# Strassen's seven products for three of the four batches of an FFN down projection

## The edit

For batches 0 to 2 a slab's 256 output rows, the batch's 12 hidden blocks and two of the three token groups are taken as a 2x2 by 2x2 block product and computed with seven products instead of eight (Strassen). The pair is the first and second group on even cores, and the second and third on odd cores, where the two are now 371 wide each. The group that is left (`REST`) is computed as before.

- Sums of activations, once a batch: T7, T4 and T3 on VectorE, T6 and T1 on GpSimd, 6 blocks of up to 384 columns each, bf16. They stand in the two up-projection slabs that are worked off ahead.
- Sums of weights, for every slab, all on GpSimd: W1 (128x1536 elements), W2 (two differences, 128x1536 in one instruction) and W3 (128x768), bf16. Each has one buffer, so W1 of the next slab waits for the product M5 of this one, W2 for M6 and W3 for M1.
- Seven products of 6 matmuls each into seven PSUM banks. VectorE adds them to `xT` by six instructions of two tiles each (`comb`).
- The scale and the shift of the previous LayerNorm are applied to the pair's columns of `xT` ahead of that, by 32 ScalarE activations a layer (`pre`) during batch 0.
- The space reserved for GpSimd's DMA descriptors is set to 4096 to make room for the sums.

```diff
-Geo = collections.namedtuple("Geo", "H NM NP NT BASE XB GRP XLD KG")
+Geo = collections.namedtuple("Geo", "H NM NP NT BASE XB GRP XLD KG PAIR REST")
...
+        mid = (512 + nt) // 2
+        g0 = [(128, 512), (512, mid), (mid, nt)]
         g1 = [(256, 512)] + g0[1:]
-        return Geo(h, nm, h + nm, nt, 128, 0, [g0, g1], g0 + [(0, 128)], [[(0, 512)] + g0[1:], [(128, 512)] + g0[1:]])
+        return Geo(h, nm, h + nm, nt, 128, 0, [g0, g1], g0 + [(0, 128)], [[(0, 512)] + g0[1:], [(128, 512)] + g0[1:]], (1, 2), 0)
     g = [(256, 640), (640, 1024), (1024, nt)]
-    return Geo(h, nm, h + nm, nt, 256, 248, [g, g], g, [g, g])
+    return Geo(h, nm, h + nm, nt, 256, 248, [g, g], g, [g, g], (0, 1), 2)
...
+KB = 6
+FREE = (14, 10, 14)
+PRODUCTS = (("M3", 2), ("M2", 3), ("M4", 1), ("M5", 0), ("M7", 4), ("M6", 5), ("M1", 6))
...
+    def token_sums(l, b, part):
+        for name in part:
+            step("tsum", l=l, b=b, j=name)
+
+    def weight_sums(l, b, i, names):
+        for name in names:
+            step("wsum", l=l, b=b, u=i, j=name, slab=Slab(dn_first(l, b) + i, (dn_first(l, b) + i) % NSLOT, 6, 256))
+
+    def dn_first(l, b):
+        return next(n for n, sl in enumerate(slabs) if sl[0] == ("dn", l, b, 0))
+
+    def down_block(l, b, i):
+        sl = get(("dn", l, b, i))
+        for name, bank in PRODUCTS:
+            key = ("sm", l, b, i, name)
+            step("smm", key=key, l=l, b=b, u=i, j=name, slab=sl, bank=bank, free=bank_free.get(bank))
+            if name == "M2":
+                step("comb", l=l, b=b, u=i, j="off1")
+            elif name == "M4":
+                step("comb", l=l, b=b, u=i, j="dg1")
+            elif name == "M5":
+                step("comb", l=l, b=b, u=i, j="off2")
+                step("comb", l=l, b=b, u=i, j="dg2")
+                if i < 7:
+                    weight_sums(l, b, i + 1, ["W1"])
+            elif name == "M6":
+                step("comb", l=l, b=b, u=i, j="dg3")
+                if i < 7:
+                    weight_sums(l, b, i + 1, ["W2"])
+            elif name == "M1":
+                step("comb", l=l, b=b, u=i, j="dg4")
+                if i < 7:
+                    weight_sums(l, b, i + 1, ["W3"])
+        for bank, last in ((2, "dg1"), (3, "dg2"), (1, "off2"), (0, "dg2"), (4, "dg3"), (5, "dg3"), (6, "dg4")):
+            bank_free[bank] = (K.vev, (last, l, b, i))
+        gi = geo.REST
+        lo, hi = GRP[l][gi]
+        for mi, bank in ((0, 7), (1, 0)):
+            m = 2 * i + mi
+            key = ("dn", l, b, m, gi)
+            step("dn", key=key, slab=sl, mcol=mi, lo=lo, hi=hi, bank=bank, free=bank_free.get(bank), l=l, b=b, t=m, gi=gi)
+            bank_free[bank] = (K.vev, key)
+            slab_done[sl.slot] = (K.tile, key)
+            tick()
+        release()
...
+                if b == 0:
+                    for c in range(2 * (p - jj), 2 * (p - jj) + 2):
+                        for gi in geo.PAIR:
+                            step("pre", l=l, j=c, gi=gi)
             if b < 3:
                 sample_ffn(l, b)
             else:
                 defer(8, lambda: sample_ffn(l, 3))
             ahead = 0
             if b < 3:
+                token_sums(l, b, ["T6", "T1"])
                 for p in range(2):
                     sl = get(("up", l, PR0[b + 1] + p))
                     for gi in range(3):
                         up(l, b + 1, p, sl, gi)
+                        if p == 0:
+                            token_sums(l, b, (["T7"], ["T4"], ["T3"])[gi])
+                        elif gi == 0:
+                            weight_sums(l, b, 0, ["W1", "W2", "W3"])
                     release()
                 ahead = 2
                 for i in range(8):
-                    sl = get(("dn", l, b, i))
-                    for mi in range(2):
-                        m = 2 * i + mi
-                        for gi, (lo, hi) in enumerate(G):
-                            key = ("dn", l, b, m, gi)
-                            tile("dn", key, sl, mi, lo, hi, (K.vev, key), l=l, b=b, t=m, gi=gi)
-                            tick()
-                    release()
+                    down_block(l, b, i)
...
+    def skew(self, l, i, off):
+
+        (lo0, hi0), (lo1, _) = self.pair(l)
+        at = 2 * i * XW + (lo1 if off else lo0) - self.geo.BASE
+        return bass.AP(self.M.xT[:, :, :].tensor, at, [[NCH * XW, 128], [XW + (lo0 - lo1 if off else lo1 - lo0), 2], [1, hi0 - lo0]])
...
+    def w1(self, b):
+        return self.M.H[:, FREE[b]:FREE[b] + 2, :].rearrange("p c n -> p (c n)")[:, 0:2 * KB * 128].rearrange("p (k c) -> p k c", k=KB)
+
+    def w2(self):
+        return self.M.rstd[:, :, :].bitcast(BF16).rearrange("p h (k c) -> p h k c", k=KB)
+
+    def w3(self):
+        return self.M.rden[:, :].bitcast(BF16)[:, 0:KB * 128].rearrange("p (k c) -> p k c", k=KB)
...
+        elif s.kind == "smm":
+            b, i, sl = s.b, s.u, s.slab
+            (lo0, hi0), (lo1, hi1) = core.pair(l)
+            n = hi0 - lo0
+            if s.free is not None:
+                w.wait_ge(*s.free)
+            for k in range(KB):
+                k1, k2 = SLOTS[b][k], SLOTS[b][KB + k]
+                if s.j == "M3":
+                    w.wait_ge(*core.slab_ready(sl, k))
+                    w.wait_ge(K.vev, ("T3", l, b))
+                    lhsT, rhs = core.weights(sl, k, 0, 128), core.H(k1, lo1, hi1)
+                elif s.j == "M2":
+                    w.wait_ge(K.gws, ("W1", l, b, i))
+                    w.wait_ge(K.vev, ("h", l, b, k, core.geo.PAIR[0]))
+                    lhsT, rhs = core.w1(b)[:, k, 128:256], core.H(k1, lo0, hi0)
+                elif s.j == "M4":
+                    w.wait_ge(*core.slab_ready(sl, KB + k))
+                    w.wait_ge(K.vev, ("T4", l, b))
+                    lhsT, rhs = core.weights(sl, KB + k, 128, 128), core.H(k2, lo0, hi0)
+                elif s.j == "M5":
+                    w.wait_ge(K.gws, ("W1", l, b, i))
+                    w.wait_ge(K.vev, ("h", l, b, KB + k, core.geo.PAIR[1]))
+                    w.wait_ge(K.vev, ("sffn", l, b))
+                    lhsT, rhs = core.w1(b)[:, k, 0:128], core.H(k2, lo1, hi1)
+                elif s.j == "M7":
+                    w.wait_ge(K.gws, ("W2", l, b, i))
+                    w.wait_ge(K.vev, ("T7", l, b))
+                    lhsT, rhs = core.w2()[:, 1, k, :], core.tsum("T7", l, k, 1)[:, 0, :]
+                elif s.j == "M6":
+                    w.wait_ge(K.gws, ("W2", l, b, i))
+                    w.wait_ge(K.gts, ("T6", l, b))
+                    lhsT, rhs = core.w2()[:, 0, k, :], core.tsum("T6", l, k, 1)[:, 0, :]
+                else:
+                    w.wait_ge(K.gws, ("W3", l, b, i))
+                    w.wait_ge(K.gts, ("T1", l, b))
+                    lhsT, rhs = core.w3()[:, k, :], core.tsum("T1", l, k, 1)[:, 0, :]
+                mm = e.matmul(PSB[s.bank][:, 0:n], lhsT=lhsT, rhs=rhs, start=(k == 0), stop=(k == KB - 1))
...
+        elif s.kind == "pre":
+            lo, hi = core.geo.GRP[l][s.gi]
+            xt = core.xT(s.j, lo, hi)
+            w.wait_ge(K.vev, "lna")
+            w.wait_ge(K.aln, ("aff", l, 0, s.gi, s.j))
+            e.activation(out=xt, in_=xt, func=AF.Identity, scale=core.lna(l, s.j, 0),
+                         bias=core.lna(l, s.j, 1)).then_inc(*K.aln.did(("pre", l, s.gi, s.j)))
...
+        elif s.kind == "tsum" and s.j in ("T7", "T4", "T3"):
+            b = s.b
+            w.wait_ge(K.vev, ("h", l, b, 2 * KB - 1, geo.PAIR[1]))
+            w.wait_ge(K.vev, ("sffn", l, b))
+            if s.j == "T4":
+                w.wait_ge(K.vev, ("T7", l, b))
+                w.wait_ge(K.gts, ("T6", l, b))
+            elif s.j == "T3":
+                w.wait_ge(K.gts, ("T6", l, b))
+            for at, n in core.runs(b):
+                b11, b12, b21, b22 = (core.half_h(l, b, kh, g, at, n) for kh in range(2) for g in range(2))
+                if s.j == "T7":
+                    ts = e.scalar_tensor_tensor(out=core.tsum("T7", l, at, n), in0=b21, scalar=-1.0, in1=b22, op0=ALU.mult, op1=ALU.subtract)
+                elif s.j == "T4":
+                    ts = e.tensor_tensor(out=b21, in0=b21, in1=b11, op=ALU.subtract)
+                else:
+                    ts = e.tensor_tensor(out=b12, in0=b12, in1=b22, op=ALU.subtract)
+            ts.then_inc(*K.vev.did((s.j, l, b)))
+        elif s.kind == "comb":
+            b, i = s.b, s.u
+            after = {"off1": "M2", "dg1": "M4", "off2": "M5", "dg2": "M5", "dg3": "M6", "dg4": "M1"}[s.j]
+            before = {"off2": "off1", "dg2": "dg1", "dg3": "dg2", "dg4": "dg3"}.get(s.j)
+            w.wait_ge(K.tile, ("sm", l, b, i, after))
+            if before is not None:
+                w.wait_ge(K.vev, (before, l, b, i))
+            elif b:
+                w.wait_ge(K.vev, ("dg4", l, b - 1, i))
+            else:
+                for gi in geo.PAIR:
+                    for c in (2 * i, 2 * i + 1):
```

(95 more changed lines are left out.)

## What the kernel has to compute

```python
    up_ext = jnp.concatenate([ffn_prev, x @ w_up], 1)
    hc = _dwconv3(up_ext, ffn_conv_w)
    g, val = jnp.split(hc, 2, -1)
    f = (jax.nn.silu(g) * val) @ w_down
    x = _ln(DEEPNORM_ALPHA * x + f, ln2_g, ln2_b)
```

## Baseline

| what | value |
|---|---|
| device time, median of 3 runs | 2792.74 us (2792.02 to 2793.68) |
| span of the profiled execution, slowest core | 2792.5 us (all cores: 2783.7 to 2792.5 us) |
| TensorE matmul busy | 2707.8 us, 97% |
| VectorE busy | 1455.1 us, 52% |
| ScalarE busy | 929.7 us, 33% |
| GpSimd busy | 515.8 us, 18% |
| share of the chain that ended last on TensorE | 91% |
| of that on the line of the down projection (L827) | 22% of the span |

### Its profile

The page is one execution under the profiler, slowest core; times in us unless marked ns, Lnnn a source line. Parts: engine busy times, 40 slices in busy tenths (PEclk is TensorE's granted clock), DMA queues, the critical chain, the costliest instruction groups (busy, mean ns, idle before and its releaser), DMA issues.

```text
span 2792.5 us, 51201 instructions; the slowest of 8 cores (2783.7 to 2792.5 us)
## 1 busy us (share of the span) xinstructions
PE 2707.8 (97%) x18428; PEld 1719.5 (62%) x18428; DVE 1455.1 (52%) x3221; ACT 929.7 (33%) x1984; POOL 515.8 (18%) x774
## 2 busy tenths in 40 slices
PE   5999999999999999999999999999999999999996
PEld 2655655666666666666655656756666666666663
DVE  0276448655355535543563574576544553554456
ACT  0476117332033103310354673173311330331136
POOL 1131036100000000000054301261000001000026
PEclk9999999999999999999999999999999999999998
DMA  9722723434433343334329425435444435444432
GB/s 130 138 45 48 201 46 62 91 66 78 80 69 72 58 84 62 71 58 83 70 39 225 82 51 163 84 62 91 75 93 90 82 62 91 76 73 73 90 71 118
DMA packets 81826, 237.72 MB, mean 85 GB/s; under 512 B 11386, under 2 KB 25986, under 8 KB 81026
## 3 DMA queue, kind: packets, MB, share of 16 engines
q0 software_dynamic: 63200, 191.02, 39.0%
q1 hardware_dynamic: 18370, 43.33, 4.7%
HBM read 407.56 MB, written 20.19 MB: 153 GB/s over the span
## 4 chain that ended last, share of the span: by engine, by line
PE 91%; ACT 2%; DVE 2%; issue 2%; DMA 2%; POOL 0%; ACTq 0%; DVEq 0%; POOLq 0%
PE ps L770 57%; PE ps L827 22%; PE ps L806 4%; PE ps L815 4%; PE ps L785 1%; DMA X<-xg 1%; PE ps L864 1%; PE ps L889 1%; PE ps L845 1%; PE ps L895 0%; ACT X L1067 0%; DMA slab<-w_in 0%; ACT xT L1074 0%; PE ps L941 0%; ACT xT L1081 0%
## 5 line engine op out<-in xcount | busy, mean ns | idle before, releaser
L770 PE MATMUL ps<-X,slab 128*128 128x386 bf16 (+6 forms) x10944 | 1690.2, 315 | 44.8 <-DMA slab<-w_in 24.1
L770 PEld LDWEIGHTS ps<-X,slab 128*128 128x128 bf16 x10944 | 1058.9, 97 | 659.7 <-issue 80.4
L827 PE MATMUL ps<-H,slab 128*128 128x384 bf16 (+2 forms) x4224 | 640.1, 313 | 1.4 <-DVE xT L1267 1.4
L1012 ACT ACTIVATE scr<-ps,fcw_s 128x384 f32<-128x384 f32 (+2 forms) x528 | 291.9, 554 | 1030.9 <-PE ps L770 1030.2
L827 PEld LDWEIGHTS ps<-H,slab 128*128 128x128 bf16 x4224 | 409.5, 97 | 226.3 <-issue 5.9
L1293 DVE SCALAR_TENSOR_TENSOR scr<-ps,fcw_s,scr 128x384 f32<-128x384 f32 (+2 forms) x528 | 307.8, 583 | 360.0 <-ACT scr L1012 350.4
L1296 DVE SCALAR_TENSOR_TENSOR scr<-ps,fcw_s,scr 128x384 f32<-128x384 f32 (+2 forms) x528 | 308.7, 585 | 56.1 <-DVE scr L1293 1.4
L1429 POOL DMA_DIRECT2D slab<-w_up x88 | 47.2, 536 | 920.0 <-PE ps L770 683.9
L1303 DVE TENSOR_TENSOR H<-scr 128x384 bf16<-128x384 f32 (+2 forms) x264 | 142.4, 539 | 98.7 <-ACT scr L1030 69.3
L1040 ACT ACTIVATE scr<-xT 128x384 bf16<-128x384 f32 (+2 forms) x192 | 93.9, 496 | 205.5 <-DVE xT L1246 88.3
L1475 POOL TENSOR_TENSOR H<-H,xT 128x384 f32<-128x384 f32 (+2 forms) x168 | 147.0, 875 | 33.0 <-DVE xT L1267 8.8
(11 more groups left out here) (178 smaller groups left out, 1459.8 us busy)
## 6 DMA issues: line engine op xcount, KB each, us to landing
slab<-w_up POOLq DMA_DIRECT2D x176, 512.0 KB, 7.2
slab<-w_dn POOLq DMA_DIRECT2D x96, 384.0 KB, 5.9
slab<-w_in POOLq DMA_DIRECT2D x56, 512.0 KB, 9.3
slab<-w_o POOLq DMA_DIRECT2D x32, 512.0 KB, 8.0
xT<-xr SPq DMA_DIRECT2D x16, 563.0 KB, 17.6
slab<-w_dl POOLq DMA_DIRECT2D x16, 512.0 KB, 6.8
xT<-spill SPq DMA_DIRECT2D x16, 499.0 KB, 13.7
xT<-gtab SPq DMA_DIRECT2D x4, 1024.0 KB, 14.1
```

The lines of the kernel that those rows point to most:

```text
L770: mm = e.matmul(PSB[s.bank][:, 0:n], lhsT=core.weights(s.slab, k, s.mcol * 128, 128), rhs=core.X(k, s.lo, s.hi), start=(k == 0), stop=(k = ...
L827: mm = e.matmul(PSB[s.bank][:, 0:n], lhsT=core.weights(s.slab, i, s.mcol * 128, 128), rhs=core.H(c, s.lo, s.hi), start=(i == 0), stop=(i = ...
L1012: e.activation(out=M.scr[s.buf][:, 0:m], in_=PSB[s.bank][:, 0:m], func=AF.Copy, scale=core.fcw(l, PR0[s.b] + s.j + s.t * NPAIR, 0)).then_i ...
```

## Measured

New time over old: 1.016, so slower.

| what | before | after |
|---|---|---|
| device time, median | 2792.74 us (2792.02 to 2793.68, 3 runs) | 2837.76 us (2835.08 to 2841.30, 4 runs) |
| ratio to before, 95% interval | | 1.016 (1.0145 to 1.0175) |
| span of the profiled execution, slowest core | 2792.5 us (core 7) | 2833.5 us (core 3) |
| the same core 3 in both | 2789.2 us | 2833.5 us |
| TensorE matmul busy, slowest core | 2707.8 us | 2693.2 us |

The kernel is 1.6% slower. In some executions one die or both ran at a lower granted clock; the times and ratios given leave these out, and where only one die of a profiled execution was disturbed, cores of the other are read.

A forecast was written before the change was run, and what follows sets the result against it. TensorE was taken to bound the kernel where the change acts, the down projection. 2792.7 us before, less 45 us of saved matmuls, plus 10 us (6 us for GpSimd's tight fit, 4 us for entry waits), gave 2757 us, range 2743 to 2795 us.

The forecast's parts named there:

- A slab gives back 0.94 us, 45 us in all.: Down projection, odd core: 42 matmuls for the pair instead of 48 save TensorE 0.94 us a slab, 45 us over 48.
- GpSimd just keeps up, at 9.1 us a slab.: Down projection: GpSimd's weight sums and loads take 9.1 us a slab, against TensorE's 9.2 us on odd cores in layer 1.
- The 6 us allowed for layer 1: Allowance of 6 us because GpSimd's sums just fit beside TensorE's down projection, in layer 1 with nothing to spare.
- The strongest way to the other side: bf16 operands in short strided runs make GpSimd half as slow again, about 2900 us.: Down projection: GpSimd takes 13 us a slab, TensorE waits for W1 and W2, about 2900 us; slower overall had chance 0.20.
- VectorE's adds of a slab, some 7 us, lie beside the path.: Down projection: six combining adds of about 1 us and two ordinary ones, some 7 us a slab, don't delay TensorE.
- 4 us for waits at the six entries.: Up projection: GpSimd's T6, T1 and first weight sums stand within some 30 us at each entry; waits cost 4 us.

## Looking back

### Why the prediction was wrong

The main cause: the sums that GpSimd makes beside the up projection hold up VectorE, TensorE runs out of PSUM banks in each of six stretches, and this costs more than Strassen's products save. Cutting only these sums of GpSimd brought the kernel from 2837.8 us to 2776 to 2779 us, below the 2792.7 us of before. The six stretches, called entries here, are the two up-projection slabs that are worked off ahead of each down projection of batches 0 to 2 in the two layers. In them GpSimd makes two sums of activations (T6, T1) and the weight sums of the first slab (W1, W2, W3), and VectorE makes three sums of activations (T7, T4, T3).

- *A slab gives back 0.94 us, 45 us in all.* Right: slab follows slab at 10.53 us instead of 11.45 us in layer 0 and at 9.25 us instead of 10.17 us in layer 1, 44 us in 48 slabs.
- *GpSimd just keeps up, at 9.1 us a slab.* Right: 3.14, 3.10 and 1.68 us for the three sums and 1.1 us for the loads make 9.0 us. The 6 us allowed for layer 1 weren't needed.
- *The strongest way to the other side: bf16 operands in short strided runs make GpSimd half as slow again, about 2900 us.* It didn't happen: 1536 bf16 columns took 3.14 us, where the fp32 adds of the kernel before (683 ns for 256 columns, 931 ns for 384) give an estimate of 3.2 us. The kernel got slower in a way that the prediction didn't name.
- *VectorE's adds of a slab, some 7 us, lie beside the path.* Right: the add that takes the products into the residual took 919 to 931 ns in all 288 cases on core 3, GpSimd busy or not. One of its operands is in PSUM.
- *4 us for waits at the six entries.* This step failed. The term was mis-sized twenty-fold: on core 3 TensorE's waits for banks grew from 6.3 to 60.8 us, and matmuls at the lower clock behind them add about 29 us. It was argued from GpSimd's durations alone, as work that fits into 30 us of up projection. Two things were missing in it.

The first is what GpSimd's work does to its neighbour. VectorE's gate product, the last step of an up-projection tile pair, took 0.54 to 0.56 us between the first two entries, and in the entries of layer 0 up to 5.79 us, in those of layer 1 up to 8.02 us. T7 took 6.72 us instead of 2.55 us. With T7 cut to one column its two instructions still took 3.02 us while GpSimd was busy. Moving all entry sums from GpSimd to VectorE, which gives VectorE more to do, made the kernel 30 us faster (2808.1 us). The Trainium skill, page "SBUF — State Buffer", section "Who interferes with whom", has the rule: a VectorE instruction with two inputs in SBUF contends with a GpSimd instruction that reads SBUF, one with at most one SBUF input (outside the modes in which VectorE uses two ports for one input) doesn't, and issue order decides which of the two is blocked. The traces agree on which instructions are held: gate product, T7 and T4, never the convolution steps (at most 0.62 us in 1056 cases) or the combining adds (0.93 us). Issue order alone doesn't cover the longest cases: the gate product stayed held through two further GpSimd instructions that began after it. That page puts the contention down to SBUF ports that the two engines share; the runs show the hold-up itself, not the ports.

The second is VectorE's own new work in the entry, T7, T4 and T3, which the sum left out. Unhindered they take 2.55, 1.39 and 1.39 us. Cutting these three alone brought 22 us, cutting GpSimd's brought 60 us. So VectorE's work is a part of the loss, and the smaller one. The two shares aren't to be added: a held instruction delays what is queued behind it. A third, smaller part is the choice of banks: the first product of the first slab took a bank that an up-projection tile had only just filled. Other banks alone brought 15 us.

The clock is why waits cost more than their length. After a wait of 3.79 us the granted clock was 0.55 on average over the next 3.76 us, most of it at the lower level of 1.2 GHz, and was full again behind that. The up projection's unchanged 10,944 matmuls were busy 1716.2 us instead of 1690.0 us.

No run that kept the whole computation was shown faster than the kernel before. With the entry sums on VectorE it took 2808.1 us, with other banks 2822.6 us; with both, on the four cores that could be compared, the even ones were ahead of before (2770.8 us at most) and the slowest, an odd one, was level (2788.4 us against 2789.4 to 2791.5 us). The 2776 to 2779 us come from a kernel that leaves sums out: they show the cause, and are no time of this computation.

### What to carry to other kernels

Work that is moved to an idle engine isn't free because it fits there. Ask what it shares with the engine next to it, and look at that engine's instructions in the same stretch: here a VectorE instruction of 0.55 us with both operands in SBUF took up to 8.02 us beside three of GpSimd's two-input adds in a row, of 1.6 to 3.1 us each, and one with an operand in PSUM kept its 0.6 us. The stretch that decides is the one where PSUM banks turn over with little slack, here the up projection, and not the one that the change speeds up; a stop of TensorE there also cost the slow matmuls that followed it, about 29 us on one core beside 54.5 us of added waits.

### What the runs showed of the hardware that was not expected

- A VectorE instruction can be held through several GpSimd instructions in a row. The gate product that began within W1 waited through W2 and W3 too, 5.78 us in layer 0 and 8.02 us in layer 1, and 8.22 us in the run with T7 cut. At other places VectorE got in between two of GpSimd's instructions: the gate product after 1.66 us, between T6 and T1, and T4 after 4.20 us, between W2 and W3. What makes the difference stays open.
- GpSimd is held as well. Its T6 piece of 742 columns took 1.41 us with VectorE's gate product waiting beside it (930.28 to 931.69); the T1 piece of the same form took 3.04 us (934.92 to 937.96), beginning while T7's first instruction ran (932.03 to 936.53). In the first entry of layer 0, W3 took 2.71 us beside T4, where it takes 1.63 us in the second.
- Its two-input add costs the same for bf16 in runs of 128 elements as for fp32 in one run: 3.14 us for 1536 columns, where the fp32 adds of the kernel before give an estimate of 3.2 us.
